# Moving the V loads of an attention stage and the loads of its combine step one iteration earlier

## What was changed

The two loads of V for unit n+1 are issued at the head of unit n, ahead of unit n's stores in SyncE's order; the first pair is issued before the first group's Q and K loads. In the combine step the two loads for tile t+1 are issued at the head of tile t, and the LSE tile gets a second buffer (the output tile had two).

```diff
             ui = 0
+            units = []
+            for g_ in range(3):
+                r_ = (1, 4, 16)[g_]
+                nq_ = min(128, 1024 // r_)
+                for p_ in range(r_):
+                    for ci_ in range((1024 // r_) // nq_):
+                        units.append((g_, r_, nq_, p_ + r_ * (3072 // r_ + ci_ * nq_ - 128)))
+
+            def v_load(u):
+                if u >= len(units):
+                    return
+                g_, r_, nq_, wk0_ = units[u]
+                vt_, b_vt_ = Vb[u % 2]
+                S.dma("sp", vt_[:, 0, :], v_d[ss(wk0_, 128, r_), 512 * g_:512 * g_ + 512], reads=[b_v_d], writes=[b_vt_])
+                S.dma("sp", vt_[0:nq_, 1, :], v_d[ss(wk0_ + 128 * r_, nq_, r_), 512 * g_:512 * g_ + 512], reads=[b_v_d], writes=[b_vt_])
+
+            v_load(0)
             for g in range(3):
...
                         lt, b_lt = l_sb[ui % 2]
+                        assert units[ui] == (g, r, nq, wk0)
+                        v_load(ui + 1)
                         ui += 1
-                        S.dma("sp", vt[:, 0, :], v_d[ss(wk0, 128, r), 512 * g:512 * g + 512], reads=[b_v_d], writes=[b_vt])
-                        S.dma("sp", vt[0:nq, 1, :], v_d[ss(wk0 + 128 * r, nq, r), 512 * g:512 * g + 512], reads=[b_v_d], writes=[b_vt])
...
-            l3, b_l3 = sb(e2, [128, 3, 4]); e3, b_e3 = sb(e2, [128, 3, 4]); m_sc, b_m_sc = sb(e2, [128, 12])
+            l3_l = [sb(e2, [128, 3, 4]) for _ in range(2)]; e3, b_e3 = sb(e2, [128, 3, 4]); m_sc, b_m_sc = sb(e2, [128, 12])
+
+            def ol_load(t_):
+                if t_ < 8:
+                    o_, b_o_ = o3[t_ % 2]; l_, b_l_ = l3_l[t_ % 2]
+                    S.dma("sp", o_[:, :, :], o_d[:, 128 * t_:128 * t_ + 128, :].rearrange("g p c -> p g c"), reads=[b_o_d], writes=[b_o_])
+                    S.dma("sp", l_[:, :, :], lse_d[:, 128 * t_:128 * t_ + 128, :].rearrange("g p c -> p g c"), reads=[b_lse_d], writes=[b_l_])
...
+            ol_load(0)
             for t in range(8):
                 ot3, b_ot3 = o3[t % 2]
-                S.dma("sp", ot3[:, :, :], o_d[:, 128 * t:128 * t + 128, :].rearrange("g p c -> p g c"), reads=[b_o_d], writes=[b_ot3])
-                S.dma("sp", l3[:, :, :], lse_d[:, 128 * t:128 * t + 128, :].rearrange("g p c -> p g c"), reads=[b_lse_d], writes=[b_l3])
+                l3, b_l3 = l3_l[t % 2]
+                ol_load(t + 1)
```

## The computation

```python
for g, (window, dilation) in enumerate(((128, 1), (512, 4), (2048, 16))):
    hs = slice(g * 4, (g + 1) * 4)                 # 4 heads of 128 per group
    o, lse = dilated_window_attention(aq[:, :, hs], ak[:, :, hs], av[:, :, hs],
                                      slopes[hs], window, dilation)
    outs.append(o); lses.append(lse)
mix_w = jax.nn.softmax(jnp.stack(lses, axis=0), axis=0)
att = jnp.einsum('gbsh,gbshd->bshd', mix_w, jnp.stack(outs, axis=0))

# dilated_window_attention, for one residue class and one block of queries:
scores = q @ k.T * Dh ** -0.5 + alibi              # masked to the window
m = max(scores); p = exp(scores - m); l = sum(p)
o = (p @ v) / l;  lse = m + log(l)
...
merged = g_att * (att @ w_proj_att) + g_mlstm * (hm @ w_proj_mlstm)
h = LN(alpha * h + merged @ w_out)
h = LN(alpha * h + moe(h))
```

## Baseline

| What | Value |
| --- | --- |
| time, median of 2 runs | 6933.23 us (6921.43 to 6945.03) |
| profiled execution: its time | 6900.27 us |
| profiled execution: span of the slowest core | 6899.1 us (all cores 6840.3 to 6899.1) |
| TensorE busy | 4056.2 us (59%) |
| VectorE busy | 2251.2 us (33%) |
| chain that ended last | DMA 51%, TensorE 24%, VectorE 9%, issue 6% |
| two largest terms of that chain | w_down loads 21%, w_gate loads 21% |
| v_d loads in that chain | 1% |

### Its profile

One profiled execution on the slowest core, in us unless ns is written; L12 is line 12 of the kernel. 1 busy time (PEld: TensorE's weight loads), 2 busy tenths in 40 slices (PEclk: granted clock), 3 DMA queues, 4 the chain that ended last, 5 costly groups with the idle time before them and its releaser, 6 DMA issues.

```text
span 6899.1 us, 59030 instructions; the slowest of 8 cores (6840.3 to 6899.1 us)
## 1 busy us (share of the span) xinstructions
PE 4056.2 (59%) x18440; PEld 1866.1 (27%) x18440; DVE 2251.2 (33%) x4788; ACT 976.0 (14%) x2120; POOL 564.1 (8%) x557
## 2 busy tenths in 40 slices
PE   3567787686133594555665656565656666665650
PEld 2233333232011241332222222222222222222220
DVE  3444424333244221531232323232323223232334
ACT  2433323222132010210000000000000000000001
POOL 0000000000121000000000010101111000001000
PEclk9678898797555797757777777777777777777765
DMA  5456697775431446129999999999999999999982
GB/s 94 85 107 103 121 169 133 117 119 87 111 85 52 75 54 136 62 76 154 152 156 154 157 154 156 151 156 154 154 155 154 157 155 159 154 157 152 159 136 91
DMA packets 833327, 881.92 MB, mean 128 GB/s; under 512 B 32956, under 2 KB 801084, under 8 KB 822912
## 3 DMA queue, kind: packets, MB, share of 16 engines
q0 software_dynamic: 749536, 713.09, 75.0%
q1 hardware_dynamic: 83488, 165.07, 7.4%
HBM read 1528.22 MB, written 62.96 MB: 231 GB/s over the span
## 4 chain that ended last, share of the span: by engine, by line
DMA 51%; PE 24%; DVE 9%; issue 6%; ACT 4%; POOL 2%; another core or an unknown queue 2%; SPq 0%; DVEq 0%; ACTq 0%; POOLq 0%
DMA t<-w_down 21%; DMA t<-w_gate 21%; PE ps L358 4%; PE ps L1053 4%; PE ps L347 3%; PE ps L882 3%; DMA t<-w_in 3%; PE ps L1078 2%; PE ps L925 2%; DVE t L267 2%; DMA t<-v_d 1%; POOL t L113 1%; PE ps L434 1%; ACT t L403 1%
## 5 line engine op out<-in xcount | busy, mean ns | idle before, releaser
L1088 DVE SCALAR_TENSOR_TENSOR t<-ps,t 128x512 f32<-128x512 f32 x1024 | 768.1, 750 | 894.4 <-PE ps L1086 788.2
L1053 PE MATMUL ps<-t 128*128 128x512 bf16 (+1 forms) x3072 | 831.7, 440 | 386.0 <-DMA t<-w_gate 300.3
L1078 PE MATMUL ps<-t 128*128 128x512 bf16 x1408 | 565.4, 582 | 633.3 <-DMA t<-w_down 631.5
L247 DVE CAST t<-ps 128x512 bf16<-128x512 f32 x220 | 151.9, 691 | 1757.1 <-PE ps L1078 1141.1
L1086 PE MATMUL ps<-t 128*128 128x512 bf16 x1024 | 465.0, 495 | 232.0 <-DVE t L1088 227.5
L1053 PEld LDWEIGHTS ps<-t 128*128 128x128 bf16 x3072 | 341.0, 114 | 868.7 <-issue 690.0
L358 PE MATMUL ps<-t 128*128 128x512 bf16 x2048 | 477.2, 394 | 65.9 <-DMA t<-w_in 25.5
L347 PE MATMUL ps<-t 128*128 128x512 bf16 x1856 | 433.6, 395 | 38.2 <-DMA t<-w_in 20.6
L1078 PEld LDWEIGHTS ps<-t 128*128 128x128 bf16 x1408 | 180.5, 135 | 1001.9 <-issue 987.0
L245 ACT COPY t<-ps 128x128 bf16<-128x128 bf16 (+4 forms) x252 | 103.7, 440 | 1682.9 <-DVE t L247 1166.1
L245 ACT CAST t<-ps 128x512 bf16<-128x512 f32 x220 | 128.3, 583 | 1408.7 <-PE ps L1078 844.3
(11 more groups left out here) (198 smaller groups left out, 3593.1 us busy)
## 6 DMA issues: line engine op xcount, KB each, us to landing
t<-w_down POOLq DMA_DIRECT2D x128, 1408.0 KB, 26.8
t<-w_gate POOLq DMA_DIRECT2D x64, 2048.0 KB, 31.8
t<-w_up POOLq DMA_DIRECT2D x64, 2048.0 KB, 28.2
t<-w_in POOLq DMA_DIRECT2D x61, 2048.0 KB, 19.0
t<-w_gate POOLq DMA_DIRECT2D x32, 1536.0 KB, 50.4
t<-w_up POOLq DMA_DIRECT2D x32, 1536.0 KB, 30.4
t<-x_win SPq DMA_DIRECT2D x32, 1024.0 KB, 8.0
h_d<-t SPq DMA_DIRECT2D x16, 1024.0 KB, 5.3
```

Source lines behind the costliest of these rows:

```text
L247: S.op(eng, lambda e: e.tensor_copy(out=out, in_=in_), reads, writes)
L1053: S.op("pe", lambda e, pG=pG, wt_=wt_, kc=kc: e.matmul(pG[:, 0:ncol], lhsT=XeT[:, kc, :], rhs=wt_[:, kc, 0:ncol], start=(kc == 0), stop=(k ...
L1078: S.op("pe", lambda e, pY=pY, fc=fc, wd_=wd_: e.matmul(pY[:, :], lhsT=HT[:, fc, :], rhs=wd_[:, fc, :], start=(fc == 0), stop=(fc == 10)), ...
L1088: S.op("dve", lambda e, pZ=pZ, t=t, cs=cs: e.scalar_tensor_tensor(out=y_acc[:, t, cs], in0=pZ[:, :], scalar=Wt_all[:, t, ex:ex + 1], in1=y ...
```

## Measured

The kernel now needs 0.98% less time.

The changed kernel takes 6887.07 us, the median of 19 runs (6811.83 to 6928.19); the kernel before, run beside it, 6928.48 us, the median of 18 runs (6881.76 to 6969.5). The ratio is 0.9902, with a 95% interval of 0.9869 to 0.9935. That is 0.0098 x 6928 = 68 us less, with an interval of 45 to 91 us. (The ratio leaves out runs in which one half of the chip was disturbed, with a lower granted clock and a longer time, and the medians of cores further down leave out such a half; the medians of the times are over all runs, so they lie closer together.)

What follows compares the result with a forecast made beforehand. In attention and combine step, some 530 us with neither an engine nor DMA full, the latency of dependent steps was taken as the bound. About 27 + 48 = 75 us less gave 6858 us, range 6815 to 6905.

Steps and rivals of the forecast that it cites:

- The combine step, forecast 47 to 49 us: Combine step: VectorE's 55.0 us of LSE waits over 8 tiles leave about 47 us to gain; the chain gives 49 us.
- the sum took off the first tile's 8.4 us: Combine step: the first tile still waits for its LSE load, up to 8.4 us, leaving about 47 for the other seven.
- The forecast of 9 to 10 us a tile: Combine step: with the load hidden, a tile should take 9 to 10 us in place of 16.75.
- The V loads, forecast 20 to 33 us, 27 in the sum: Attention: the product's 18 waits for V, 33.4 us in all, should go; 20 to 33 us gained, about 27 counted.
- the discount: Attention: 20 to 33 us counted from 33.4 us of V waits, since softmax steps may take up part of the slack.
- No cost from the first pair of V: Attention's start: the pair delays the first Q and K loads, but VectorE waits 54.3 us for w_pm anyway; no cost.
- The next tile's load queues behind the last tile's store: Combine step: the next tile's load waits behind that store, but still has most of a tile to land.
- The experts do not give the gain back: Experts, DMA engines full: they merely start earlier; otherwise, with Q and K late, about 6950 us; slower by over 2%: chance 0.03.
- The forecast gain of 75 us: Attention and combine step together: about 27 + 48 = 75 us less, 1.1%.

## Looking back

### Why the prediction was right

The main cause of the 68 us (45 to 91) is that two groups of loads, those of V and those of the combine step, left the chain of dependent steps of stages in which no engine was full and the DMA engines were mostly idle. In the kernel before, VectorE, the busiest engine, worked for 174.97 of the attention's 405.7 us and the DMA engines for about a third (length, busy us of TensorE, its weight loads, VectorE, ScalarE and GpSimd, granted clock, DMA share, GB/s):

```profile
1735.70:2141.40 405.70, 136.80 (x640) 70.19 (x640) 174.97 (x768) 108.77 (x512) 96.40 (x140) 0.50 0.34 92
```

In the combine step it was 47.8 of 132 us and a fifth. By the medians of the eight cores, the V loads gave 405.1 - 380.7 = 24 us in the attention, the output and LSE loads 133.0 - 88.0 = 45 us in the combine step. Each was shown alone: with the V loads alone moved, the attention took 383.8 us and the combine step its old 133.7; with the combine loads alone moved, the combine step took 88.0 us and the attention no less than its old time (414.1 us, the 9 us more mostly in waits for K that both kernels have). When 60 of the 64 V loads and 12 of the 16 combine loads were left out of the changed kernel altogether, the part took 467.0 us in place of 468.6, so next to nothing of them was left to gain.

**The combine step, forecast 47 to 49 us: 45 us.** VectorE had waited 55.0 us for eight LSE loads, and the sum took off the first tile's 8.4 us, which no earlier issue can hide. After the change one wait of 7.8 us is left. The forecast of 9 to 10 us a tile was met with 9.97. What the 45 lack to the forecast is mostly a wait that grew: in every second tile ScalarE now first copies the last tile's transposed result and then takes the exponential of the new tile, so VectorE's eight waits for that exponential went from 3.8 to 7.6 us. The first line is the kernel before, the second the changed one, both on core 6:

```profile
DVE t L828 <- ACT t L827: 3.8, 8, 0.5
DVE t L852 <- ACT t L851: 7.6, 8, 1.5
```

A tile did not sink to its 5.9 us of VectorE work (47.14 us over 8 tiles). Of the 41 us in which VectorE was idle in those 88, the waits for ScalarE and TensorE make 14.5 (7.6 and 6.9), the first tile's LSE 7.8; most of the rest are the gaps of about 0.1 us between its own 188 dependent instructions.

**The V loads, forecast 20 to 33 us, 27 in the sum: 24 us.** The bound was the 33.4 us that the product waited for V on the traced core, and the reason for the discount was that steps of the softmax might take up part of the slack. That reason did not show. From the first to the last output store within each of the three groups, added up, the eight cores gained 25 to 31 us against waits of 24.0 to 33.4 us, so nearly the whole wait came off. The discount fitted for another reason, and that was luck: the traced core was the slowest, its attention the longest, and the other cores of the same execution waited only 24.0 to 30.5 us. On the traced core itself the attention went from 421.2 to 382.3 us, 39 us, 5.5 more than the wait row shows. That excess lies at the start of the second and third group, where its two waits for K went from 39.6 to 33.8 us. This is scatter between executions rather than the change: on six of the eight cores the same waits were 29.6 to 31.2 us before and 30.4 to 32.8 after.

**No cost from the first pair of V: right, but for another wait than the one named.** The prediction let the first Q and K loads come late because VectorE's first step waits 54.3 us for w_pm anyway. The pair did hold SyncE's queue for 20.4 us ahead of those loads, as this timeline of the changed kernel's core 6 shows (start, length, what), and its first output store came 93.25 us after the last mLSTM store, where it had come 94.29 us after it; as medians of the eight cores it was 93.2 and 92.3 us, and 93.2 too with the combine loads alone moved, that is, without the early pair.

```profile
1736.83 0.36 SPq L113 DMA_DIRECT2D hmT_d<-t  x1
...
1749.39 20.35 SPq L113 DMA_DIRECT2D t<-v_d  x2
1769.78 0.43 SPq L113 DMA_DIRECT2D t<-qT_d  x1
...
1830.08 0.32 SPq L113 DMA_DIRECT2D o_d<-t  x1
```

But VectorE's first step reads the scores and the bias, not w_pm; the profile infers whom an instruction waited for, and here the name is not a load that the step needs. What sets the first unit's end is GpSimd. Its first addition of the padding mask stands in its queue behind the loads of w_pm that it issues one after the other, and the scores lie ready for about 30 us before it (31.1 us is VectorE's longest wait for it before, 29.27 after). That is the slack in which the Q and K loads could come late. The first line is the kernel before, the others the changed one:

```profile
DVE t L778 <- POOL t L774: 62.2, 96, 31.1
...
1821.10 0.53 POOL L113 DMA_DIRECT2D t<-w_pm  x1 [5.07 <-DMA t<-w_pm]
1821.64 2.77 POOL L791 TENSOR_TENSOR t<-t 128x256 f32<-128x256 f32 x4
1822.48 0.42 DVE L795 TENSOR_REDUCE t<-t 128x1 f32<-128x256 f32 x1 [29.27 <-POOL t L791]
```

**The next tile's load queues behind the last tile's store, but has time to land: right.** In the changed kernel's SyncE queue the loads for a tile are issued half a microsecond behind the store of the tile two before. The tile that these are for starts on VectorE (the last line) 7.1 us after its LSE load was issued, and such a load lands after 4.3 us:

```profile
2184.20 0.36 SPq L113 DMA_DIRECT2D attT_d<-t  x1
2184.66 0.45 SPq L113 DMA_DIRECT2D t<-o_d  x1
2185.21 0.46 SPq L113 DMA_DIRECT2D t<-lse_d  x1
...
2192.33 0.15 DVE L846 TENSOR_TENSOR t<-t 128x4 f32<-128x4 f32 x1
```

**The experts do not give the gain back: right, as far as can be read.** Their stretch is 3.8 ms long with the DMA engines full, so it could have absorbed a shift. Between the two profiled executions the part became 70 us shorter and the mean span of the eight cores 66 us (6868.0 to 6802.2). When the combine step was run four times over, 240 us were added ahead of them, and the cores ended 221 us later on average; the 19 us between are within the scatter of that stretch from one execution to another.

The forecast gain of 75 us was thus met with 70 us in the part and 68 us at the end, and the time of 6887 us lies in the range of 6815 to 6905, 29 us above the 6858 forecast.

### What to carry to other kernels

Two buffers did not hide the loads by themselves: V and the outputs had two all along, but each load was issued behind the last iteration's store in a queue that works in order, so its latency stood in the chain of all eight combine tiles and, on the traced core, in 18 waits over 32 units. Where a stage leaves all engines mostly idle, look in the waits for short loads that come back once per iteration, take off the first one, and move the issue ahead by an iteration, ahead of the stores; the sum of those waits is a fair size for the gain when the stages behind merely start earlier. Read it on more than the slowest core, since an exposed latency differs from core to core. And check in the code what an instruction reads before a wait's label is believed: the load named here for the first unit was not one that it reads.

### What the runs showed of the hardware

The time of a short load is mostly latency: in the changed kernel's list of DMA issues (KB each, median us from issue to landing) a piece of V lands after 2.2 us whether it has 64 or 128 KB. Small transfers issued half a microsecond behind a larger one in the same queue took about as long as that one: the LSE load of 6 KB 4.3 us behind a load of 768 KB with 4.6, the LSE store of 1 KB 1.8 us behind an output store of 128 KB with 2.2, and that of 2 KB 3.5 us behind one of 256 KB with 3.3. Whether the order in the queue does this, or the small pieces that an LSE transfer consists of, no run separates.

```profile
t<-o_d SPq DMA_DIRECT2D x8, 768.0 KB, 4.6
...
t<-v_d SPq DMA_DIRECT2D x47, 128.0 KB, 2.2
...
t<-v_d SPq DMA_DIRECT2D x16, 64.0 KB, 2.2
...
lse_d<-t SPq DMA_DIRECT2D x16, 1.0 KB, 1.8
t<-lse_d SPq DMA_DIRECT2D x8, 6.0 KB, 4.3
```

The Trainium skill's page "DMA: Bandwidth & Descriptors" (section "Anatomy of one DMA — SWDGE (gpsimd) path") gives a fixed part of about 2.0 us per DMA, whatever its size, for the path by way of GpSimd; no run here measures that path by itself, and the 1.8 and 2.2 us measured here, on SyncE's queue, lie close to it.

What was not expected is how much an exposed load differs between cores and executions. Between the output stores of the first and the eighth unit of the first group, the eight cores took 67.3 to 74.6 us in the kernel before and 67.2 to 75.8 us with the combine loads alone moved, and it was not the same core that was slow in both (cores 6 and 7). With the V loads early, in the changed kernel, it was 57.8 or 57.9 us on all eight. Taking the load out of the chain made the stage shorter and also more even: the attention took 399 to 421 us over the cores before and 379 to 382 us after (376 to 386 with the combine step run four times, a spread that lies at the start of the stage and of the groups).
